# Fourteen tiles of a modulation product on GpSimd and ScalarE in place of VectorE, in a two-layer hybrid encoder

**Profiler page.** One profiled execution on the slowest core, in us unless ns is written; L12 is line 12 of the kernel. 1 busy time (PEld: TensorE's weight loads), 2 busy tenths in 40 slices (PEclk: granted clock), 3 DMA queues, 4 the chain that ended last, 5 costly groups with the idle time before them and its releaser, 6 DMA issues.

```text
span 1350.6 us, 17196 instructions
## 1 busy us (share of the span) xinstructions
PE 1298.7 (96%) x6802; PEld 1004.0 (74%) x6802; DVE 904.1 (67%) x1537; ACT 532.5 (39%) x796; POOL 243.6 (18%) x201
## 2 busy tenths in 40 slices
PE   6899999999999999999999999999999999999997
PEld 3445767776788888888876677777778888888886
DVE  5985777856877777758657958575675555553335
ACT  2523223533633334434218443443363333343323
POOL 0640200533300000000029432053330000000003
PEclk9998999999999999999989999989999999999998
DMA  9455643122466666755317151122223233333321
GB/s 389 170 125 172 134 152 102 40 66 91 170 189 191 199 194 196 252 203 188 95 61 201 52 96 50 35 87 68 77 91 97 94 94 98 105 95 94 94 94 63
DMA packets 65232, 170.90 MB, mean 127 GB/s; under 512 B 14336, under 2 KB 27008, under 8 KB 64256
## 3 DMA queue, kind: packets, MB, share of 16 engines
q1 hardware_dynamic: 65152, 169.81, 40.3%
HBM read 162.07 MB, written 7.72 MB: 126 GB/s over the span
## 4 chain that ended last, share of the span: by engine, by line
PE 78%; DVE 14%; DMA 2%; issue 2%; POOL 1%; ACT 1%; SPq 0%; ACTq 0%; POOLq 0%; DVEq 0%
PE bank L558 20%; PE bank L560 20%; PE bank L559 20%; PE bank L681 3%; PE bank L708 2%; PE bank L573 1%; PE bank L675 1%; PE bank L567 1%; PE bank L873 1%; PE bank L836 1%; DVE xa L1275 1%; PE bank L578 1%; DVE xa L1281 1%; PE bank L845 1%; DMA cf<-in_consts 1%
## 5 line engine op out<-in xcount | busy, mean ns | idle before, releaser
L558 PE MATMUL bank<-ym_r,scr_r 128*128 128x512 f32 x688 | 268.7, 391 | 6.4 <-DVE hm_r L1942 4.2
L560 PE MATMUL bank<-hm_r,scr_r 128*128 128x512 f32 x688 | 267.8, 389 | 0.0
L559 PE MATMUL bank<-ym_r,ring_r 128*128 128x512 f32 x688 | 267.8, 389 | 0.0
L1344 DVE TENSOR_TENSOR ring_r<-ring,scr_r 128x1024 fp32r<-128x1024 f32 x134 | 165.5, 1235 | 86.1 <-ACT scr_r L2097 85.9
L2097 ACT ACTIVATE scr_r<-ring 128x1024 fp32r<-128x1024 f32 x146 | 153.4, 1052 | 129.5 <-DMA ring<-in_w_down 105.3
L558 PE MATMUL bank<-scr_r 128*128 128x512 f32 x480 | 188.6, 393 | 2.8 <-DVE ym_r L1876 2.8
L559 PE MATMUL bank<-scr_r,ring_r 128*128 128x512 f32 x480 | 187.4, 390 | 0.0
L558 PEld LDWEIGHTS bank<-ym_r,scr_r 128*128 128x128 f32 x688 | 129.1, 188 | 38.2 <-issue 7.8
L560 PEld LDWEIGHTS bank<-hm_r,scr_r 128*128 128x128 f32 x688 | 129.1, 188 | 26.7
L559 PEld LDWEIGHTS bank<-ym_r,ring_r 128*128 128x128 f32 x688 | 129.1, 188 | 26.6
L2438 ACT ACTIVATE scr<-bank,pb 128x512 f32<-128x512 f32 x86 | 67.0, 779 | 194.9 <-PE bank L560 194.9
(11 more groups left out here) (395 smaller groups left out, 2036.9 us busy)
## 6 DMA issues: line engine op xcount, KB each, us to landing
ring<-in_w_up SPq DMA_DIRECT2D x88, 512.0 KB, 3.6
ada<-in_w_ada SPq DMA_DIRECT2D x80, 512.0 KB, 3.6
ring<-in_w_down SPq DMA_DIRECT2D x44, 512.0 KB, 3.5
ring<-in_w_in SPq DMA_DIRECT2D x33, 512.0 KB, 4.3
scr<-in_w_ada SPq DMA_DIRECT2D x16, 512.0 KB, 14.1
ring<-in_w_out SPq DMA_DIRECT2D x16, 512.0 KB, 3.5
pa<-in_par_a SPq DMA_DIRECT2D x2, 2144.5 KB, 12.7
xa<-in_x SPq DMA_DIRECT2D x1, 2048.0 KB, 8.0
```

What stands on the lines that cost most here:

```text
L558: first = mm(dst, w_hi, x_hi, start=start, stop=False)
L559: mm(dst, w_lo, x_hi, start=False, stop=False)
L560: return first, mm(dst, w_hi, x_lo, start=False, stop=stop)
L1344: V.tensor_tensor(ring_r[:, slot(l, n), :], ring[:, slot(l, n), :], high[:, slot(l, n), :].bitcast(F32), ALU.subtract)\
```

**Timings so far.**

| | us |
|---|---|
| median of 3 runs | 1355.19 |
| the runs | 1354.09, 1355.19, 1362.82 |
| the profiled execution, its own time | 1352.38 |
| its span, first to last instruction | 1350.6 |
| PE's mean granted clock, share of full | 0.978 |

**Reference program.**

```python
c_act = jax.nn.silu(c)
for l in range(DEPTH):
    mod = c_act @ w_ada[l] + b_ada[l]
    sh1, sc1, g1, sh2, sc2, g2 = [m[:, None, :] for m in jnp.split(mod, 6, axis=-1)]
    h = x * (1.0 + sc1) + sh1
    z = h @ w_in[l]
    ...
    x = layer_norm(DN_ALPHA * x + (1.0 + g1) * (ym @ w_out[l]), ln1_g[l], ln1_b[l])
    h = x * (1.0 + sc2) + sh2
    x = layer_norm(DN_ALPHA * x + (1.0 + g2) * conv_ffn(h, w_up[l], conv_w[l], conv_b[l], w_down[l]),
                   ln2_g[l], ln2_b[l])
```

**Patch.** Tiles 0 to 9 stay as they are. Tiles 10 to 23 are taken from DVE (`i < MOD_SPLIT`). POOL multiplies such a tile by silu(c) in its slot (`mod_product`, semaphore `ada_prod`): tiles 10 to 21 in one go after the shifted S5 states, ahead of the wait for `gm_var`, and tiles 22 and 23 after the power. ACT then adds up the slot with an Identity whose accumulator goes to the column of `mods` (`mod_sums`), which frees the slot (`ada_used`); its fourteen sums are put between its other work. For the new semaphore one of the old ones is given up: the first four `early` tiles now share one.

```diff
+MOD_SPLIT = 10
...
-        early_in = [ctx.enter_context(nc.semaphore(f"early_in{i}")) for i in range(len(early) // 2)]
+        early_in = [ctx.enter_context(nc.semaphore(f"early_in{i}")) for i in range(len(early) // 2 - 1)]
...
-                sp.dma_start(early[i], w_ada[0, i]).then_inc(early_in[i // 2], 16)
+                sp.dma_start(early[i], w_ada[0, i]).then_inc(early_in[max(i // 2 - 1, 0)], 16)
...
-                v.wait_ge(early_in[f // 2], 32)
+                v.wait_ge(early_in[max(f // 2 - 1, 0)], 64 if f < 4 else 32)
...
                 def mods_mix(i):
-                    if l == 0:
+                    if l == 0 and i < MOD_SPLIT:
                         modulation_body(i)
...
+                def mod_sums(l, *tiles):
+
+                    if l:
+                        return
+                    for i in tiles:
+                        a.wait_ge(S["ada_prod"], i - MOD_SPLIT + 1)
+                        a.wait_ge(S["ada_used"], MOD_PRE + i)
+                        A(ada[:, i % ARING, :], ada[:, i % ARING, :], ACT.Identity,
+                          accum_out=mods[:, MOD_PRE + i:MOD_PRE + i + 1]).then_inc(S["ada_used"], 1)
...
                 evict(AT[G0])
                 win_after(l, G0)
+                mod_sums(l, 10, 11)
                 attend(10)
                 level_exp(3)
                 attend(11)
                 level_exp(4)
+                mod_sums(l, 12)
                 evict(AT[G1])
                 win_after(l, G1)
                 level_exp(5)
+                mod_sums(l, 13)
                 attend(12)
                 level_exp(6)
+                mod_sums(l, 14)
                 attend(13)
...
                 ins.then_inc(S["s5_yev"], 1)
+                mod_sums(l, 15)
                 evict(AT[AV0])
                 win_after(l, AV0)
+                mod_sums(l, 16)
                 attend(14)
                 evict_turned(AT[AV0])
+                mod_sums(l, 17)
                 attend(15)
                 level_exp(7)
                 level_exp(8)
                 evict(AT[AV1])
                 win_after(l, AV1)
+                mod_sums(l, 18, 19)
                 attend(16)
                 evict_turned(AT[AV1])
                 level_exp(9)
+                mod_sums(l, 20)
                 attend(17)
                 level_exp(10)
                 level_exp(11)
+                mod_sums(l, 21)
                 a.wait_ge(S["proj_out"], l * NPROJ + AT[AV1] + 1)
                 A(avt[:, :, :], avt[:, :, :], ACT.Gelu_apprx_tanh).then_inc(S["gm_act"], 1)
+                mod_sums(l, 22)
                 evict(AT[AU0])
                 for c in range(CT):
                     a.wait_ge(S["s5_y"], l * CT + c + 1)
                     A(ys[:, c, :], ys[:, c, :], ACT.Gelu_apprx_tanh).then_inc(S["s5_gelu"], 1)
                 attend(18)
                 a.wait_ge(S["proj_out"], l * NPROJ + AT[G1] + 1)
+                mod_sums(l, 23)
                 A(ym[:, 6, :], ym[:, 6, :], ACT.Sigmoid)
...
+            def mod_product(i):
+
+                slot = i % ARING
+                g.wait_ge(ada_in[slot], 16 * (i // ARING + 1))
+                G.tensor_tensor(ada[:, slot, :], ada[:, slot, :], silu_c[:, :], ALU.mult).then_inc(S["ada_prod"], 1)
...
                 if l == 0:
                     win_low(l, G1)
+                    for i in range(MOD_SPLIT, MOD_MIX - 2):
+                        mod_product(i)
                 for j in (AV0, AV1, AU0, AU1):
                     win_low(l, j)
                 g.wait_ge(S["gm_var"], l + 1)
                 G.tensor_tensor(st[:, 56:60], st[:, 56:60], neg_half[:, 0:4], ALU.pow).then_inc(S["gm_sd"], 1)
+                if l == 0:
+                    for i in range(MOD_MIX - 2, MOD_MIX):
+                        mod_product(i)
                 weights_low(0)
```

More of the change, by code:

```diff
@@ L348, in trunk @@
             **sems("dve_chain", "act_chain", "pool_chain"),
-            **sems("silu_then_raw", "ada_used", "ln_par", "ln_sq", "ln_sumx", "ln_sumq", "ln_stat", "ln_var", "ln_sd",
+            **sems("silu_then_raw", "ada_prod", "ada_used", "ln_par", "ln_sq", "ln_sumx", "ln_sumq", "ln_stat", "ln_var", "ln_sd",
                    "ln_rstd", "ln_bcast", "ln_normed", "ln_x", "pe_tile", "h_par", "h_ready", "resid_mm", "resid"),
```

**Outcome.** New time over old: 1.0087, so slower.

The kernel after takes 1368.01 us (median of 18 runs, 1361.76 to 1375.24), the kernel before on the same chip 1355.07 us (18 runs, 1347.12 to 1363.30). The ratio is 1.0087, 95% interval [1.0070, 1.0104]: the change costs 11.8 us by the ratio and 12.9 by the medians, a slowdown, though one under 1%. The forecast was 1366.0. The profiled execution of after has a span of 1360.3 us, against 1350.6 before.

The account below looks back on a forecast made before the run. PE was taken as the bound (96% busy), with VectorE nearly full beside it. Terms 0.9 - 0.1 + 1.2 + 7.5 + 1.7 = 11.2 us on the 1355.2 median gave 1366, range 1357 to 1373.

Parts of the forecast that it names:

- The start: VectorE's first tile waits for four transfers instead of two, delaying PE's first projection: +0.9 us (0 to 2.45).
- Level 0: At PE's 2.02 us wait, 1.1 us is gained, then lost again at the states: -0.1 us (-2.8 to +1.0).
- Tiles 12 and 13, 20 and 21: Before levels 3 and 10, paired GpSimd products hold VectorE beyond its slack: +1.2 us (0 to 3).
- ScalarE's sums: Sums of about 1.15 us each on ScalarE mostly fit in gaps or delay things with slack: 0.
- Tile 22: Before the glu PE waits for ScalarE, queued at sum 22 behind variance, pow and product 22: +7.5 us (5.9 to 10).
- The clock: Behind the gap before the glu, PE runs a stretch at half clock: +1.7 us (0 to 3.4).
- Product and sum 23 run inside the gap: Tile 23's product on GpSimd in the glu's gap, its sum on ScalarE between value and sigmoid: 0.
- Rival B: GpSimd's products hold VectorE through the shared port where PE has no slack: 4 to 5 us more, 1371; chance 0.22.
- the prediction's own sign: PE waits of over 3 us in all between 175 and 235 us would speak for Rival B.
- Rival A: Not slower: VectorE's relief shows, ScalarE passes the S5 gelus by 238.7, sum 22 hidden: about -2.8, 1352.4; chance 0.08.
- Rival C: Only the wait before the glu is real; start, pairs and clock cost nothing: 7.5 us, 1362.7; chance 0.10.

**Why the prediction came out as it did.**

The time (1368.0 against 1366.0) and the sign were right, and the main term, the glu's wait, was read correctly. That the time came within 2 us is partly luck: several terms were too small, and the terms as the trace has them add up to 15.1 us against the forecast's 11.2. The steps one by one, forecast beside what was measured:

- *The start*, +0.9: +1.41 at the first projection (39.46 against 38.05), of which the change explains about 1.0. The first tile came 2.68 us late (the forecast said 2.45), but the statistics waited another 0.32 us for PE, whose first sixteen matmuls had taken 10.05 us instead of 8.81. That comes without the change too: with tiles 10 to 12 one place later, where nothing is shared, they took 10.10, and the first projection was at 39.51. Where PE was not late (tiles 22 and 23 back), the shared semaphore moved the projection to 39.03. Why PE's first matmuls differ stays open. What the start is worth in the end wasn't resolved: its own experiment gives -4.3 to +2.3 us.
- *Level 0*, -0.1: +0.5 in the waits (2.02 fell to 0.53, then 2.0 for the states). The mechanism is the one described: both operations of the exponent waited for a product each.
- *Tiles 12 and 13, 20 and 21*, +1.2: 1.9 in three waits at L709. Within its bounds. The first pair hit level 2 (0.78) more than level 3 (0.15).
- *ScalarE's sums*, 0: the sums without the products cost 0.6 to 2.3 us, which can't be told from 0. But sum 20, which waits for its product, does hold the exponential of level 10 (VectorE idles 1.47 us instead of 0.69). The forecast counted that delay only at the gelu, not at the level.
- *Tile 22*, +7.5: the wait was 7.29, and with tiles 10 to 21 left on VectorE 5.71, where 5.9 was forecast. The chain of the four queues was read correctly.
- *The clock*, +1.7: 2.3 on the glu itself, and a longer stretch at 266 to 273 (6.8 us, before 3.4) that wasn't foreseen, 1.7 more. That makes 4.0, more than twice the term and above its bound of 3.4.

Against the 15.1 us stand the 5.7 that the profiled execution of before lost to half clock ahead of level 0 and that of after didn't; a span only 9.7 us longer comes of that, and the medians, 12.9 apart, lie between. The forecast's end of the bounds at 1376 is 1 us high: the terms' upper bounds add up to 19.85, which on the median gives about 1375.

**The step that doesn't carry further** is "Product and sum 23 run inside the gap [...]: 0", and with it the belief, in the expectations, that the 7.5 us were the price of sum 22's place. For the kernel after the 0 held, but only because of the gap. Moving the sum away closed it (7.29 to 0.41) and gave back 1.5 to 2.9 us; taking tiles 22 and 23 back from GpSimd gave 5.1 to 6.6. The times alone hardly part these two, with some 4 us of doubt on each, but the traces do: 3.8 and 9.7 us less than after from level 0 to the layer norm. Much of the glu's wait is owed twice: to the queue that stands at sum 22, and to products 22 and 23, which hold VectorE's scalings, and sum 23 with them, which holds ScalarE's later work and through it GpSimd's squares. A wait that has a second cause just behind it isn't worth its length.

**Rival B was undervalued as a mechanism.** It was given 4 to 5 us and 0.22. By the prediction's own sign it was not what happened here: PE's waits between 175 and 235 us are 1.9, under the 3 named. In the kernel after itself what it names, waits at the states and levels, is 3.9 us in all: with the 1.5 that level 0 gained, 2.4 net, where the forecast had 1.1 net in its own terms and the rival 4 to 5 more. But with the glu's wait nearly out of the way (1.44) the products cost 11.2 us by the medians, and cutting each into four gave back 7.4 to 9.6. The Trainium skill (page SBUF — State Buffer, section Who interferes with whom) has the rule behind this rival: the first of the two engines to issue keeps the shared ports for its whole instruction, and the other blocks fully. That fits what was measured here: 2.46 us for an operation of 0.42 behind a product of 2.35 to 2.6, and 0.83 to 0.96 behind quarters of 0.73 us (the median of 56).

**Rival A** had its decision point right, and it fell against it: when PE was ready for the glu, at 237.19, ScalarE stood waiting to begin sum 22, until 241.50. Its relief was about right too: 3.7 us without the start, and 1.8 to 3.7 with the tiles left out. **Rival C** failed, since the waits at the states and levels and the glu at half clock show in the trace; only the start's price is unresolved.

Open remains how much of the end result is clock. The two profiled executions differ by 5.7 us ahead of level 0, mostly in half clock, where the change does nothing but shift the start; and the medians and the ratios of one kernel differ by up to 4 us.

**What to carry to other kernels.**

Before work is moved from VectorE to GpSimd, look at the longest single instruction that it puts there, not at the sum: each VectorE operation with two operands in SBUF can wait for the whole of it (2.46 us instead of 0.42 here), and where work has to go there, cutting it in pieces is the cheap repair even though GpSimd then works longer. A moved piece is only free if nothing behind it in the new queue is on another engine's path: here one sum of 1.05 us, standing behind a chain of four engines, made PE wait 7.3 us. And before a wait is priced at its length, see what would be late next without it.

**What the runs showed of the hardware that was not expected.**

**Half clock ahead of the change.** In five profiles the first projection starts at 37.8 to 38.1 us (before among them); all five show half clock again at about 113 and 127 us, for 10.2 us in all. In the nine that start it at 38.9 to 39.5, seven have none there, one has 3.4 us and one 10.2. So a projection that starts about 1 us later went mostly with some 5 us less lost behind it, and one of the nine (tiles 10 to 12 one place later) has the old semaphores. That is what fourteen single executions have in common, not a shown cause; it would explain why the start's delay is hard to find in the times.

**Spread.** The kernel before ran from 1347.1 to 1363.8 us. A single execution can't tell effects of under 1% here.

**A smaller GpSimd instruction costs little.** A product over 128x1024 took 2.35 to 2.61 us, four over 128x256 0.73 us each, 2.9 together: 0.5 us for three more instructions.
